# Two places of the query weights hold gathered rows at once and are filled a second time; the later tiles' queries run one or two a batch

### What does this kernel compute?

```python
def peer(h, w_q, keys, u, v):
    ...
        q = (hb @ w_q).reshape(PEER_BLOCK, PEER_HEADS, 2, PEER_DQ // 2)
        s = jnp.einsum('thid,ikd->thik', q, keys).astype(jnp.float32)
        s1, i1 = lax.top_k(s[:, :, 0], PEER_TOPK)
        s2, i2 = lax.top_k(s[:, :, 1], PEER_TOPK)
        cand = (s1[..., :, None] + s2[..., None, :]).reshape(PEER_BLOCK, PEER_HEADS, PEER_TOPK * PEER_TOPK)
        sc, ci = lax.top_k(cand, PEER_TOPK)
        e = (jnp.take_along_axis(i1, ci // PEER_TOPK, axis=-1) * N_KEYS
             + jnp.take_along_axis(i2, ci % PEER_TOPK, axis=-1))
        g = jax.nn.softmax(sc, axis=-1)
        act = jax.nn.gelu(jnp.einsum('thkd,td->thk', u[e], hb).astype(jnp.float32), approximate=False) * g
        return jnp.einsum('thk,thkd->td', act.astype(hb.dtype), v[e])
```

### Which lines change?

The first two chunks of the query weights (for queries 0 to 7) give their places to rows 2 to 5 as soon as tile 0's queries have used them. Their weights are loaded a second time, as chunks named "again", into the places of the other two chunks, once queries 8 to 15 have been formed there; rows 6 to 9 follow when queries 0 to 7 are done. The later tiles' sixteen queries run in the order 8 to 15, 0 to 7, over twelve batches instead of six. The list of places, the pace of the routing pieces and of the scores within tile 0, and TensorE's order ahead of the first batch are changed with it: the third chunk's queries and their scores now come before the first permutation.

```diff
+def queries_chunk(m):
+    return ("again", W_PQ + m // 4) if m < 8 else ("big", W_PQ + m // 4)
...
-            use(("big", W_PQ + i // 4), ("pq", i))
+            use(queries_chunk(i), ("pq", i))
...
+    yield "PQ0", 2
     yield "N2", 1
+    yield "PS", 2
     yield "PERM", 0
-    yield "PQ0", 2
     for u in range(4):
         yield "SPREAD", u
-    yield "PS", 2
...
-QUERIES = (1, 4, 4, 3, 2, 2)
+QUERIES = (1, 1, 2, 1, 2, 1, 2, 1, 2, 1, 1, 1)
+QUERY_ORDER = [8, 9, 10, 11, 12, 13, 14, 15, 0, 1, 2, 3, 4, 5, 6, 7]
+FIRST_TODO = len(QUERIES)
...
-G_BATCHES = 17
+G_BATCHES = 11
...
-ROW_OF = [0, 1, ROW_G, ROW_E, ROW_S, ROW_C, 0, 1, ROW_G, 2, 3, ROW_S, ROW_C, 0, 1, 4, 5, ROW_G, 2, 3, ROW_S, 6, 7,
-          ROW_C, 0, 1, 4, 5, ROW_G, 2, 3]
-for _ in range(3):
-    ROW_OF += [8, 9, 6, 7, ROW_C, 0, 1, 4, 5, ROW_G, 2, 3]
+ROW_OF = [0, 1, ROW_G, ROW_E, ROW_S, 2, 3, 4, 5, ROW_C] * 2 + [0, 1, ROW_G, ROW_E]
+ROW_OF += [ROW_S, 2, 3, 4, 5, ROW_C, 0, 1, ROW_G, ROW_S, 2, 3]
+ROW_OF += [6, 7, 4, 5, ROW_C, 0, 1, ROW_G, 2, 3, 6, 7]
 while len(ROW_OF) < T * SLOTS:
-    ROW_OF += [8, 9, 6, 7, ROW_C, 0, 1, 4, 5, 2, 3]
-ROW_OF = ROW_OF[:T * SLOTS]
+    ROW_OF += [4, 5, ROW_C, 0, 1, 2, 3, 8, 9, 6, 7]
+ROW_OF[T * SLOTS - 6:] = [1, 2, 4, 5, ROW_C, 0]
...
+        def due(b):
+            if t == 0 and b < FIRST_TODO:
+                return own * b / (FIRST_TODO - 1)
+            if t == 0:
+                return own + (total - own) * (b + 1 - FIRST_TODO) / (NB - 2 - FIRST_TODO)
+            return total * (b + 1) / (NB - 4)
...
-                yield "PQ", None, m
+                yield "PQ", None, QUERY_ORDER[m]
...
-            while done < total and done < total * (b + 1) / (NB - 4):
+            while done < total and done < due(b):
...
-        return n - (n > self.extra)
+        return n - (n > self.extra) + (self.chunks[n][0] == "again")
...
-                        K.wait_full(pool, ("pq", 4 * (k // 2 - 1) + 3))
+                    if old is None and 2 <= k < 6:
+                        K.wait_full(pool, ("pq0", 1))
+                    if old is None and 6 <= k < 10:
+                        K.wait_full(pool, ("pq", 4 * (k // 2 - 3) + 3))
...
             K.wait_weights(pe, ("big", W_PQ + 2))
-            queries(2, (0, 1))
+            K.wait_bank(pe, ("pq0", 2))
+            queries(2, (0, 1, 2, 3))
             pe.wait_ge(S["h_pool"], 1)
-            norm2_pe(K, pe, 1, False)
-            permute(0, 0, False)
-            queries(2, (2, 3))
+            norm2_pe(K, pe, 1)
+            K.wait_taken(pe, ("pq0", 2))
+            scores(0, 2)
+            permute(0, 0)
             for u in range(4):
                 spread_out(0, u)
-            K.wait_taken(pe, ("pq0", 2))
-            scores(0, 2)
...
-                    wt = K.weights(("big", W_PQ + m // 4), KD, 512)
+                    wt = K.weights(queries_chunk(m), KD, 512)
+                    K.wait_weights(pe, queries_chunk(m))
```

More of the change, by code:

```diff
@@ L406, in expert_order @@
         placing = ["GATES", "PERM", "REST", "PLACE"]
-        todo = [("PIECE", 0, 1)] * PART_PIECES + [(what, 0, 1) for what in placing] if t == 0 else []
+        todo = [("PIECE", 0, 1)] * PART_PIECES + [(what, 0, 1) for what in placing if what != "REST"] if t == 0 else []
+        own = len(todo)
         if t < T - 1:
@@ L537, in load_weights @@
             if r >= RING:
-                old = r - RING + (r - RING >= self.extra)
+                old = next(i for i in range(n) if i != self.extra and self.turn(i) == r - RING)
                 sp.wait_ge(self.S["psum_full"], self.G.number(self.last[self.chunks[old]]) + 1)
             src, width = {
-                "big": (io["w_big"], CHUNK), "small": (io["w_small"], KD * 64),
+                "big": (io["w_big"], CHUNK), "again": (io["w_big"], CHUNK), "small": (io["w_small"], KD * 64),
                 "uq": (io["w_uq"], KQ * 512), "ukv": (io["w_ukv"], 2048)}[kind]
@@ L825, in norm2_act_take, with norm2_pe @@
                                     K.bank(name)[:, :].rearrange("p (k n) -> p k n", k=4)), name)
-def norm2_pe(K, pe, t, ready=True):
+def norm2_pe(K, pe, t):
     for c in range(2):
         name = ("n2", t, c)
-        if ready:
-            K.wait_bank(pe, name)
+        K.wait_bank(pe, name)
         for k in range(4):
@@ L1853, in experts @@
     spare = {0: K.at(o + 11264, 2 * D), 1: K.at(K.pool_n - 2 * D, 2 * D), ROW_C: K.at(o + 2816, 2 * D),
-             ROW_G: K.at(o + 768, 2 * D), ROW_E: K.at(o + 6912, 2 * D), ROW_S: K.at(o + 9216, 2 * D)}
+             ROW_G: K.at(o + 768, 2 * D), ROW_E: K.at(o + 4864, 2 * D), ROW_S: K.at(o + 9216, 2 * D)}
     st = K.st
@@ L1921, in _ @@
                         K.wait_full(pool, ("ps", 0, 3))
-                    if old is None and k not in spare:
-                        K.wait_full(pool, ("pq", 4 * (k // 2 - 1) + 3))
+                    if old is None and 2 <= k < 6:
+                        K.wait_full(pool, ("pq0", 1))
+                    if old is None and 6 <= k < 10:
+                        K.wait_full(pool, ("pq", 4 * (k // 2 - 3) + 3))
                     if old is not None:
@@ L1993, in _ @@
             deviation(2)
+            take_queries(2)
             norm2_act_take(K, act, (1,))
-            take_queries(2)
+            act.wait_ge(S["stats_sq"], 9)
+            take_scores(0, 2)
             scaled(2)
@@ L1998, in _ @@
                 take_spread(0, u)
-            act.wait_ge(S["stats_sq"], 9)
-            take_scores(0, 2)
             take_queries(3)
@@ L2007, in _ @@
                     K.wait_full(act, ("pq", i))
-                    if i == 8:
+                    if i == 0:
                         act.wait_ge(S["v_done"], last_batch(ROW_E) + 1)
@@ L2055, in out, with permute @@
                 K.full(mm)
-            def permute(t, i, ready=True):
+            def permute(t, i):
                 name = ("perm", t, i)
-                if ready:
-                    K.wait_bank(pe, name)
+                K.wait_bank(pe, name)
                 pe.wait_ge(S["perm_in"], 1 + PARTS.index((t, i)))
@@ L2101, in _ @@
                 out(h, t)
-            for name in (("n2", 1, 0), ("n2", 1, 1), ("perm", 0, 0), ("pq0", 2)):
-                K.wait_bank(pe, name)
             K.wait_weights(pe, ("big", W_PQ + 2))
-            queries(2, (0, 1))
+            K.wait_bank(pe, ("pq0", 2))
+            queries(2, (0, 1, 2, 3))
             pe.wait_ge(S["h_pool"], 1)
-            norm2_pe(K, pe, 1, False)
-            permute(0, 0, False)
-            queries(2, (2, 3))
+            norm2_pe(K, pe, 1)
+            K.wait_taken(pe, ("pq0", 2))
+            scores(0, 2)
+            permute(0, 0)
             for u in range(4):
                 spread_out(0, u)
-            K.wait_taken(pe, ("pq0", 2))
-            scores(0, 2)
             K.wait_weights(pe, ("big", W_PQ + 3))
@@ L2123, in _ @@
                     m = i
-                    if m == 0:
+                    if m == QUERY_ORDER[0]:
                         K.wait_taken(pe, ("n2", 2, 1))
-                    wt = K.weights(("big", W_PQ + m // 4), KD, 512)
+                    wt = K.weights(queries_chunk(m), KD, 512)
+                    K.wait_weights(pe, queries_chunk(m))
                     K.wait_bank(pe, ("pq", m))
@@ L2133, in _ @@
                     if (t, i) == (1, 0):
-                        K.wait_taken(pe, ("pq", 15))
+                        K.wait_taken(pe, ("pq", QUERY_ORDER[-1]))
                     scores(t, i)
```

### Where does the old version spend its time?

How to read it: one execution, slowest core, us unless ns; L and a number is a source line. 1 busy time by engine, 2 the same in 40 slices (tenths; PEclk the granted TensorE clock), 3 DMA queues, 4 the chain that set the end, 5 groups by cost and what they waited for, 6 DMA issues and landing times. The chain is left out here.

```text
span 3639.1 us, 41602 instructions
## 1 busy us (share of the span) xinstructions
PE 2773.3 (76%) x15518; PEld 1302.6 (36%) x15518; DVE 2086.7 (57%) x4837; ACT 853.0 (23%) x1938; POOL 1022.5 (28%) x888
## 2 busy tenths in 40 slices
PE   7999799989766655565589997999887665555554
PEld 4555556556212111111155455655652121111110
DVE  4966631155796676555459566311557956765554
ACT  1126630022322111111111266300223231111111
POOL 0000400023544444444300005000335454444442
PEclk9999899999888767777789998999998797677776
DMA  5222523327999999999942315323389999999997
GB/s 229 99 104 75 210 96 116 148 110 289 396 420 419 421 413 418 421 420 419 398 160 96 129 66 214 119 93 129 129 330 398 420 420 421 415 418 421 418 419 306
DMA packets 134633, 1013.91 MB, mean 279 GB/s; under 512 B 15376, under 2 KB 17104, under 8 KB 25372
## 3 DMA queue, kind: packets, MB, share of 16 engines
q0 software_dynamic: 110592, 805.36, 53.8%
q1 hardware_dynamic: 19968, 193.12, 14.0%
q10 hardware_dynamic: 3872, 12.78, 1.0%
HBM read 1007.10 MB, written 4.10 MB: 278 GB/s over the span
## 5 line engine op out<-in xcount | busy, mean ns | idle before, releaser
L2335 DVE CUSTOM_DVE_ANT_0 arena<-arena 128x1024 f32<-128x1024 f32 x768 | 934.5, 1235 | 558.6 <-DMA arena<-in_experts_dram,arena 542.8
L1926 POOL DMA_INDIRECT arena<-in_experts_dram,arena x768 | 878.2, 1143 | 1140.0 <-PE bank L2154 863.4
L2154 PE MATMUL bank<-arena 128*32 128x512 f32 x3072 | 595.8, 917 | 726.0 <-DVE arena L2347 726.0
L1975 ACT COPY arena<-bank 128x512 f32<-128x512 f32 x544 | 318.2, 586 | 942.4 <-PE bank L2077 911.8
L2154 PEld LDWEIGHTS bank<-arena 128*32 128x32 f32 x3072 | 104.3, 141 | 1106.2 <-DVE arena L2347 882.6
L2077 PE MATMUL bank<-hn,consts 128*32 128x512 f32 x2240 | 336.1, 731 | 0.0
L861 DVE SCALAR_TENSOR_TENSOR arena<-arena,vec 128x399 f32<-128x399 f32 (+1 forms) x576 | 315.4, 627 | 0.0
L965 PE MATMUL bank<-hT,arena 128*128 128x384 f32 x896 | 293.7, 492 | 10.1 <-PEq L625 10.1
L1738 PE MATMUL bank<-hT,arena 128*128 128x384 f32 x768 | 257.6, 489 | 0.0
L2077 PE MATMUL bank<-arena,consts 128*32 128x512 f32 x2112 | 254.9, 624 | 1.4 <-DVE arena L2290 1.4
L965 PEld LDWEIGHTS bank<-hT,arena 128*128 128x128 f32 x896 | 172.2, 193 | 129.4 <-issue 13.6
(11 more groups left out here) (269 smaller groups left out, 3039.8 us busy)
## 6 DMA issues: line engine op xcount, KB each, us to landing
arena<-in_w_big_dram SPq DMA_DIRECT2D x80, 2048.0 KB, 8.2
arena<-sums_scratch ACTq DMA_DIRECT2D x24, 512.0 KB, 6.3
arena<-in_experts_dram,arena POOLq DMA_INDIRECT x768, 15.0
arena<-mod_scratch SPq DMA_DIRECT2D x8, 1024.0 KB, 12.4
arena<-in_w_uq_dram SPq DMA_DIRECT2D x6, 768.0 KB, 4.7
arena<-in_w_ukv_dram SPq DMA_DIRECT2D x2, 1024.0 KB, 4.9
arena<-in_h0T_dram SPq DMA_DIRECT2D x2, 1024.0 KB, 5.6
out_new_state_dram<-arena SPq DMA_DIRECT2D x8, 256.0 KB, 3.1
```

The costliest lines, as they stand in the source:

```text
L1926: nc.gpsimd.indirect_dma_start(row(k), None, io["experts"], bass.IndirectOffsetOnAxis(ap=ei[:, t % 2, column(t, n):column(t, n) + 1], axis ...
L1975: K.took(nc.scalar.copy(spread_h[:, SPREAD_PLACES[place], c * 512:(c + 1) * 512], K.bank(name)[:, :]), name)
L2154: mm = nc.tensor.matmul(K.ps[ACC[c]][32 * a:32 * a + 32, :], Z[:, j % 2, a, 28 - 4 * r:60 - 4 * r], rw[:, D + c * 512:D + (c + 1) * 512], ...
L2335: nc.vector.tensor_tensor_reduce(out=U_rows, in0=U_rows, in1=spread_h[:, SPREAD_PLACES[spread_places()[n_use][0]], :], scale=1.0, scalar=0 ...
```

### What were the times without the change?

| | |
|---|---|
| time, median of 3 runs | 3651.66 us (3648.88 to 3655.78) |
| the profiled execution's own time | 3641.04 us |
| its span | 3639.1 us |
| mean granted TensorE clock | 0.871 of full speed |
| busy: TensorE | 2773.3 us (76%) |
| busy: VectorE | 2086.7 us (57%) |
| busy: GpSimd | 1022.5 us (28%) |
| busy: ScalarE | 853.0 us (23%) |
| traffic, all DMA queues | 1013.91 MB, mean 279 GB/s |

### Did it help?

The changed kernel took 3605.64 us (median of four runs, 3603.43 to 3616.49), the kernel before in the same job 3650.27 us. The profiled execution took 3603.43 us, with a span of 3601.6 us against 3639.1 us.

A forecast was written before the change was run, and what follows sets the result against it. The expert stage was taken as gather-bound, its beginning losing 42 us per layer as TensorE held batches back. About 6 gathers, 15 us a layer, refill included, gave 30 us over two layers: 3621 us, range 3600 to 3648.

The forecast's parts named there:

- The bottleneck: Expert stage bound by gathers, its beginning short by about 18 MB, 42 us per layer, as TensorE holds batches back.
- one query a batch costs about 9.8 us: Sixteen later queries spread over twelve batches: a one-query batch costs as much as its gathers; a two-query batch takes 13.24 us.
- the four more places as what closes the ramp: Start of expert stage: first gathers get ten places instead of six, so the empty stretch near 820 us closes.
- the refill as a cost of 10 us a layer: Second load of query weights in the expert stage: 4.2 MB or 10 us a layer, already counted in the gain.
- the way to the other side: Strongest counter-case: ten places do not keep queues fuller, refill's 8.4 MB cost 20 us, time 3672 us; slower 0.08.
- the new order was put at nothing: Ahead of the first batch: moved permutation may delay the first gather a few us, but TensorE stays as busy.
- the rows cycle behind the ramp as before: Expert stage after its ramp: rows cycle over as many places as before; no size given.
- The 15 us a layer: Expert stage's gain: about 6 gathers, 15 us a layer, refill and a not yet full ramp included; two layers 30 us.
- 22 us at the twelfth batch: Ramp: twelfth batch ends near 950 us instead of about 972, with some two gathers fewer ahead.

### Why was the prediction right, and where its reasons were not?

The forecast was 3621 us, 30 us faster, within 3600 to 3648; measured were 3605.64 us and 39 us.

Below, times within a stage are counted from the layer's first gather, since the traces of the two kernels were already 4.0 us apart before any changed code ran.

**The bottleneck was named rightly.** The forecast said that the beginning of the expert stage, not its long middle, is where the time is lost, that TensorE holds the batches back when it forms several queries in one, and that one query a batch costs about 9.8 us. In the kernel after such a batch took 9.8 us, and from the 41st sum of layer 0 to the 94th both kernels took 534.6 us, 10.1 a batch. The two stages, first gather to last sum, became 12.1 and 14.2 us shorter, where 15 each was forecast.

**The main cause is TensorE's order in the ramp, above all the spread.** Its two parts are the later tiles' queries, taken one or two a batch instead of up to four (the spread), and the third chunk's queries and scores, run in the time in which TensorE had stood for the gates (the new order). At the 41st batch the spread alone gave 10.7 us in layer 0 and 8.9 in layer 1, the new order alone 4.2 and 4.7, both without early places 14.2 and 11.6, the whole change 16.7 and 17.0. By the whole times the spread alone took 3625.3 us against 3645.2 (ratio 0.9950), the new order alone 3631.0 (0.9966), both 3619.1 against 3645.9 (0.9934); the intervals of the two alone overlap (0.9934 to 0.9965 and 0.9953 to 0.9978), and it is the traces that put the spread first. With everything as in the kernel after but the queries in bursts of up to four, some of them in later batches than before, nothing was left (1.0011): rows are released by a sum that stands behind 14.08 us of queries. In the run of the spread alone the slower pace of the routing pieces and a row list of its own came with it; these were not tried apart.

**The step that failed: the four more places as what closes the ramp.** The forecast led with them. They do fill the queues early: 342 against 252 GB/s in the first 40 us. But little of what is landed early is used earlier, because the batches are paced by TensorE: with the places put back as before, the 41st batch came 2.5 us later in layer 0 and 5.3 in layer 1. With the old order ahead of the first batch the early places gave next to nothing (0.9949 with them, 0.9950 without; 0.4 and 1.5 us at the 41st batch). Only with both other parts is there a difference, 0.9893 against 0.9934, some 15 us, of which the two stages show 9; the intervals hardly part, and the same early places without the refill gave 0.9923.

**The step that failed: the refill as a cost of 10 us a layer.** It was worked out as if the queues were full. With the second load left out (the later tiles then use other weights and choose other experts) the time was 0.9923 of before, no gain over 0.9893, and the 41st batch came at 448.0 us against 447.8. On the way the refill delayed some batches by about 2 us, which were made up. Its 4.2 MB a layer lie in gaps that the place waits leave. For the same reason the way to the other side, 20 us lost to the refill, did not come about.

**The step that failed: the new order was put at nothing.** The forecast allowed the moved permutation a delay of the first gather of a few us and no gain. The delay was there, 0.4 us (40.8 against 40.4 us from the ranking ahead of it), but the first sum came 5.1 us earlier, and alone the new order was worth 4.2 and 4.7 us at the 41st batch; with the old order put back the kernel took 20 us more (3626.7 us). The row to read was TensorE's idle time ahead of the permutation, 6.75 us, with 5.6 us of ready work queued behind it.

**The step that failed: the rows cycle behind the ramp as before.** They do in the middle, but the list's new end takes two places again after seven gathers. The last two steps took 11.6 and 14.7 us instead of 10.0 and 11.8, 4.6 us lost in layer 0, and 11.6 and 11.0 instead of 9.9 and 9.9 in layer 1, 2.8 us. Every run with the new end shows such a loss; the new order alone, which kept the old list, took 9.9 and 11.8 us there.

**Why the sum was still near.** By luck in part: its errors offset one another. The 15 us a layer were put together as 22 us at the twelfth batch less some gathers ahead, with the refill paid. The traces show the twelfth sum 13.8 us earlier in both layers and the 41st 16.7 and 17.0, less 4.6 and 2.8 at the end: 12.1 and 14.2 us. In the kernel before the twelfth sum started at 963.7 us on the trace from which the forecast was made, where the forecast has it end at 972: once its queries are done that kernel runs at 7.4 to 8.5 us a batch, faster than the transfers, on rows that are already there. So the ramp lost less than was thought, while the new order gave what was not counted and the refill did not cost what was.

**What stays open.** Of the 37.5 us between the two profiled spans, the two stages give 26.3. Another 3.6 lie ahead of the first gather, where the trace of before had the lower clock (0.79 against 0.96 between 440 and 480 us), and 7.3 between layer 0's last sum and layer 1's first gather (784.4 us before, 777.1 after). That second stretch took 778.1 us without the refill and 781.0 to 786.2 in the other runs, the new order alone 785.0; whether the change shortens it was not settled. So the 9 us above the forecast are not gained in the stages, which gave less than forecast. The four runs of the kernel after lie 13 us apart, so some of the 9 may be of this kind.

### What carries over to other kernels?

Where buffers are released by an instruction in one engine's fixed order, count what stands ahead of that instruction in each round; more buffers gave little here (2.5 and 5.3 us a layer at best) while that round set the pace. Work on that engine that can wait is best dealt out in pieces that fit the spare time of a round, and work that is ready belongs in front of a wait, not behind it. Traffic that fell into gaps cost nothing here in the end: price extra bytes by the DMA share of the stretch where they land, not by the full rate. And compare two traces from a mark just ahead of the changed code: from the start of the span the new order alone seemed worth 10.8 us at the 41st batch of layer 0, of which 6.6 were there before it ran.

### What did the runs show of the hardware?

Two kinds of DMA shared the engines at almost no price while there were gaps: the refill added 4.0 MB to a stretch of 80 us at 314 GB/s, some batches came about 2 us later, and the 41st batch came at 447.8 us with it and at 448.0 without. That transfers started by different engines run on the same 16 DMA engines and interleave is stated by the Trainium skill, "DMA: Bandwidth & Descriptors", section "Issuing engines are not separate DMA queues"; the trace agrees as far as the share of those engines was 0.80 without the refill and 0.89 with it.

The first two dot products of a layer took nearly three times as long as the later ones, before and after. The timeline of the kernel after (L2348 the dot product, L1906 and L1908 GpSimd's part of the norm):

```profile
796.64 3.54 DVE L2348 CUSTOM_DVE_ANT_0 arena<-arena 128x1024 f32<-128x1024 f32 x1 [5.49 <-DMA arena<-in_experts_dram,arena]
796.72 2.37 POOL L1906 TENSOR_TENSOR hn<-hn,arena 128x1024 f32<-128x1024 f32 x1
...
799.17 3.22 POOL L1908 TENSOR_TENSOR hn<-hn,arena 128x1024 f32<-128x1024 f32 x1
...
800.11 3.37 DVE L2348 CUSTOM_DVE_ANT_0 arena<-arena 128x1024 f32<-128x1024 f32 x1
...
803.41 1.21 DVE L2348 CUSTOM_DVE_ANT_0 arena<-arena 128x1024 f32<-128x1024 f32 x1
```

While GpSimd's two operations ran, a dot product took 3.54 and 3.37 us; the next one, behind them, 1.21 us. The Trainium skill, "SBUF — State Buffer", section "Who interferes with whom", says that a VectorE instruction with two SBUF inputs contends with a GpSimd instruction that reads SBUF. The trace agrees, 3.37 against 1.21 us, though no run took GpSimd's two operations away from there. After the batch's four products VectorE stood 9.84 us for ScalarE's gelu, which ran behind TensorE's query, so here it cost nothing.
